# Gate sums between grid lines from VectorE's minimum instead of TensorE matmuls, in a DMA-fed encoder layer

### What does this kernel compute?

```python
def gla_chunked(q, k, v, log_a, strict):
    ...
    cum = jnp.cumsum(log_a.reshape(B, H, N, C, dk), axis=3)
    last = cum[:, :, :, -1:, :]
    q_e = qc * jnp.exp(cum)
    k_e = kc * jnp.exp(-cum)
    k_end = kc * jnp.exp(last - cum)
    scores = jnp.einsum('bhnqd,bhnkd->bhnqk', q_e, k_e)
    ...
    decay = jnp.exp(last[:, :, :, 0, :]).transpose(2, 0, 1, 3)
    def step(state, inp):
        dec, kv_n = inp
        return dec[..., None] * state + kv_n, state
```

### What does the change do?

The 16-column matmuls go, and with them the constant `between` (64 of 480 columns of the constants' transfer). VectorE takes the minimum of the running sums over each line in their place (all log gates are negative, so the minimum is the sum at the line's end), for the four heads at u = 49, and builds the sums between lines by a memset and six small additions. ScalarE's `e_q` moves from u = 48 to u = 49 and takes each head after VectorE's minimum of it; `e_off` moves to u = 50, in place in SBUF; the keys' exponentials move from 49, 50 to 50, 51; the memory query moves from u = 51 to u = 53 on TensorE.

```diff
+                if u == 49:
+                    for h in range(GH):
+                        act.wait_ge(g_half_sums, h + 1)
                         last = act.activation(e_q[:, h].rearrange("p d (r j) -> p (d r) j", j=OC),
...
+                if u == 50:
+                    act.wait_ge(g_off, 1)
+                    act.activation(off.rearrange("p h d i -> p (h d i)"), off.rearrange("p h d i -> p (h d i)"), ACT.Exp,
+                                   scale=1.0 / TAU).then_inc(g_eoff, 1)
-                if u in (49, 50):
-                    for h in (2 * (u - 49), 2 * (u - 49) + 1):
+                if u in (50, 51):
+                    for h in (2 * (u - 50), 2 * (u - 50) + 1):
...
+                if u == 49:
+                    for h in range(GH):
+                        dve.wait_ge(g_cum, h // 2 + 1)
+                        dve.tensor_reduce(half_sums[:, h], ps[:, CUM_BANK[h], :].rearrange("p (g j) -> p g j", j=GW), AX, ALU.min
+                                          ).then_inc(g_half_sums, 1)
+                    link(dve.memset(off.rearrange("p h d i -> p (h d i)"), 0.0))
+                    dve.wait_ge(g_half_sums, GH)
+                    for d, (near, next_, far) in enumerate(((slice(1, 12, 5), slice(2, 8, 5), 3), (slice(4, 15, 5), slice(8, 14, 5), 12))):
+                        s = half_sums[:, :, d * NROW:(d + 1) * NROW]
+                        near, next_, far = off[:, :, d, near], off[:, :, d, next_], off[:, :, d, far:far + 1]
+                        link(dve.tensor_tensor(near, s[:, :, 0:3], s[:, :, 1:4], ALU.add))
+                        link(dve.tensor_tensor(next_, near[:, :, 0:2], near[:, :, 1:3], ALU.add))
+                        last = dve.tensor_tensor(far, next_[:, :, 0:1], near[:, :, 2:3], ALU.add)
+                    last.then_inc(g_off, 1)
...
+                    dve.wait_ge(g_eoff, 1)
...
-                                at = T + (2 * h + d) * 16
-                                mm = pe.matmul(ps[:, 6, at:at + 16], decays, between[:, d, b, :], start=b == 0, stop=b == NT - 1)
...
-                for n, (c, bank, at) in enumerate(((MQ, 4, 51), (NQ, 6, 63))):
+                for n, (c, bank, at) in enumerate(((MQ, 4, 53), (NQ, 6, 63))):
```

More of the change, by code:

```diff
@@ L125 @@
 V_ATTN, V_MEM, V_FFN, V_OUT, V_BGF, V_BGB, V_NQ, V_NK, V_MQ, V_MK, V_COLS = 0, 16, 32, 48, 64, 68, 72, 73, 74, 75, 76
-C_IDENT, C_COLMASK, C_CUM, C_BETWEEN, C_COLS = 0, 128, 160, 416, 480
-C_FOLD, C_FOLD2, C_ONES, C_TO_A, C_TO_OWN, C_ALL = 480, 544, 672, 800, 928, 1056
+C_IDENT, C_COLMASK, C_CUM, C_COLS = 0, 128, 160, 416
+C_FOLD, C_FOLD2, C_ONES, C_TO_A, C_TO_OWN, C_ALL = 416, 480, 608, 736, 864, 992
 ATT = [("mem", 0, 4, 57), ("mem", 1, 5, 58), ("na", 0, 4, 77), ("na", 1, 5, 78), ("na", 2, 6, 87), ("na", 3, 7, 88)]
@@ L223, in build_layer @@
         e_off = squares[:, 1024:1152].rearrange("p (h d c r) -> p h d c r", h=GH, d=2, c=NROW)
+        off = squares[:, 1024:1152].rearrange("p (h d i) -> p h d i", h=GH, d=2)
+        half_sums = squares[:, 1152:1184].rearrange("p (h g) -> p h g", h=GH)
         keys_of = {MK: keys, GKEY: keys, NKEY: na_v[:]}
@@ L263, in build_layer @@
         cum_sums = const[:, C_CUM:C_CUM + 2 * P].rearrange("p (d t) -> p d t", d=2)
-        between = const[:, C_BETWEEN:C_BETWEEN + 64].rearrange("p (d b i) -> p d b i", d=2, b=NT)
         to_A = const[:, C_TO_A:C_TO_A + 2 * TQ].rearrange("p (a m) -> p a m", a=2)
@@ L304, in build_layer @@
         g_q, g_qe, g_scored, g_masked = (sem("g_" + n) for n in "q qe scored masked".split())
+        g_half_sums, g_off, g_eoff = (sem("g_" + n) for n in "half_sums off eoff".split())
         q_dup, qT, q_squared, q_summed, q_rstd, qT_evac = (sem("q_" + n) for n in
@@ L605, in _ @@
                     act.activation(v, v, ACT.Ln, bias=1.0).then_inc(g_soft, 1)
-                if u == 48:
-                    act.wait_ge(g_cum, 2)
-                    act.activation(e_off.rearrange("p h d c r -> p (h d c r)"), ps[:, 6, T:T + P], ACT.Exp, scale=1.0 / TAU)
+                if u == 49:
                     for h in range(GH):
+                        act.wait_ge(g_half_sums, h + 1)
                         last = act.activation(e_q[:, h].rearrange("p d (r j) -> p (d r) j", j=OC),
@@ L1112, in _ @@
                                 decays = la[:, 2 * b + d, h * GK:(h + 1) * GK]
-                                pe.matmul(ps[:, CUM_BANK[h], d * T + b * P:d * T + (b + 1) * P], decays, cum_sums[:, d, :],
-                                          start=True, stop=True)
-                                at = T + (2 * h + d) * 16
-                                mm = pe.matmul(ps[:, 6, at:at + 16], decays, between[:, d, b, :], start=b == 0, stop=b == NT - 1)
+                                mm = pe.matmul(ps[:, CUM_BANK[h], d * T + b * P:d * T + (b + 1) * P], decays, cum_sums[:, d, :],
+                                               start=True, stop=True)
                     mm.then_inc(g_cum, 1)
@@ L1310 @@
     consts[:, C_IDENT:C_IDENT + P] = p[:, None] == p[None]
-    tile_row, rho = p // TQ, np.arange(NROW)
-    for b in range(NT):
-        r_of = 2 * b + tile_row
-        c, r, at = rho[None, :, None], rho[None, None, :], r_of[:, None, None]
-        ends = 0.5 * ((at == c) | (at == r)) + 1.0 * ((at > np.minimum(c, r)) & (at < np.maximum(c, r)))
-        for d, valid in enumerate((c < r, c > r)):
-            lo = C_BETWEEN + (2 * d + b) * 16
-            consts[:, lo:lo + 16] = (ends * valid).reshape(P, 16)
+    tile_row = p // TQ
     halves = [stream(h) for h in range(COLSPLIT)]
```

### What did one profiled run look like?

How to read it: one execution, slowest core, us unless ns; L and a number is a source line. 1 busy time by engine, 2 the same in 40 slices (tenths; PEclk the granted TensorE clock), 3 DMA queues, 4 the chain that set the end, 5 groups by cost and what they waited for, 6 DMA issues and landing times.

```text
span 576.3 us, 5915 instructions; the slowest of 8 cores (571.9 to 576.3 us)
## 1 busy us (share of the span) xinstructions
PE 490.6 (85%) x2392; PEld 231.4 (40%) x2392; DVE 115.2 (20%) x197; ACT 130.2 (23%) x220; POOL 39.0 (7%) x51
## 2 busy tenths in 40 slices
PE   8899999998999999999997787668686666776765
PEld 4688676474555653343332222222121222222221
DVE  3679734517641021020000000000000000000000
ACT  4667433925433240022000000000000000000010
POOL 1022601210301001000000000000000000000000
PEclk9899999999999999999999899998989999999999
DMA  7999999996999999999999999999999999999994
GB/s 228 344 326 336 342 325 342 334 321 237 325 319 348 342 343 347 335 325 337 346 343 326 334 337 339 346 321 347 341 334 342 333 343 336 334 342 322 338 346 172
DMA packets 31464, 188.45 MB, mean 327 GB/s; under 512 B 3213, under 2 KB 3469, under 8 KB 10702
## 3 DMA queue, kind: packets, MB, share of 16 engines
q1 hardware_dynamic: 31280, 187.68, 96.8%
q10 hardware_dynamic: 158, 0.40, 0.3%
HBM read 187.80 MB, written 0.26 MB: 326 GB/s over the span
## 4 chain that ended last, share of the span: by engine, by line
DMA 49%; PE 47%; SPq 1%; DVE 1%; ACT 1%; issue 0%; DVEq 0%; ACTq 0%
DMA raw<-wstream 34%; PE ps L941 17%; PE ps L934 15%; DMA keys_gla<-wstream 11%; DMA A_late<-wstream 4%; PE ps L1006 3%; PE ps L1190 3%; PE ps L948 2%; PE ps L954 1%; PE ps L1113 1%; PE ps L968 1%; PE ps L1125 1%; PE ps L1089 1%; PE ps L1019 1%; DVE w_lo L724 1%; SPq L369 0%
## 5 line engine op out<-in xcount | busy, mean ns | idle before, releaser
L941 PE MATMUL ps<-raw,x1T_s 128*64 128x512 f32 x384 | 92.9, 604 | 31.1 <-DMA raw<-wstream 31.0
L746 DVE TENSOR_TENSOR hT_s<-ps,silu_g 128x256 f32<-128x256 f32 x11 | 4.7, 425 | 298.3 <-PE ps L948 298.3
L941 PEld LDWEIGHTS ps<-raw,x1T_s 128*64 128x64 f32 x384 | 23.6, 136 | 91.1 <-DMA raw<-wstream 61.1
L934 PE MATMUL ps<-w_hi,A_hi 128*128 128x512 f32 x128 | 53.3, 416 | 4.4 <-DVE w_lo L724 3.7
L724 DVE TENSOR_TENSOR w_lo<-raw,w_hi 128x1024 fp32r<-128x1024 f32 x38 | 49.8, 1315 | 33.9 <-ACT w_hi L498 33.8
L934 PE MATMUL ps<-w_lo,A_hi 128*128 128x512 f32 x128 | 50.7, 396 | 0.0
L934 PE MATMUL ps<-w_hi,A_lo 128*128 128x512 f32 x128 | 50.6, 395 | 0.0
L498 ACT ACTIVATE w_hi<-raw 128x1024 fp32r<-128x1024 f32 x38 | 39.9, 1060 | 23.6 <-PE ps L934 16.5
L941 PE MATMUL ps<-raw,own_x 128*64 128x512 f32 x160 | 39.5, 606 | 0.0
L701 ACT ACTIVATE gate_f<-ps,stat 128x512 f32<-128x512 f32 x11 | 7.6, 687 | 116.3 <-PE ps L941 116.3
L934 PEld LDWEIGHTS ps<-w_hi,A_hi 128*128 128x128 f32 x128 | 24.3, 190 | 17.2 <-DVE w_lo L724 6.5
(11 more groups left out here) (201 smaller groups left out, 516.1 us busy)
## 6 DMA issues: line engine op xcount, KB each, us to landing
raw<-wstream SPq DMA_DIRECT2D x112, 1024.0 KB, 28.2
w_late<-wstream SPq DMA_DIRECT2D x18, 1024.0 KB, 20.2
A_late<-wstream SPq DMA_DIRECT2D x12, 1024.0 KB, 23.1
stage<-wstream SPq DMA_DIRECT2D x10, 1024.0 KB, 32.9
keys_gla<-wstream SPq DMA_DIRECT2D x7, 1024.0 KB, 32.2
k_e<-wstream SPq DMA_DIRECT2D x7, 1024.0 KB, 32.3
memory<-wstream SPq DMA_DIRECT2D x6, 1024.0 KB, 32.6
stage<-memT SPq DMA_DIRECT2D x3, 512.0 KB, 12.5
```

The costliest lines, as they stand in the source:

```text
L934: mm = pe.matmul(ps[:, BANK[c] + t, :], tokens(2 * q + k, part, t), w[:, s, k, :], start=q == 0 and k == 0 and n == 0, stop=q == 7 and k = ...
L941: mm = pe.matmul(ps[k * TQ:(k + 1) * TQ, bank, :], stationary(k), raw[slot[u // 2]][:, 2 * (u % 2) + k, :], start=first, stop=last)
```

### What were the times without the change?

| | |
|---|---|
| median of 3 runs | 577.47 us |
| the profiled execution: its own time | 578.17 us |
| its span on the slowest core (core 2) | 576.3 us |
| spans of the 8 cores | 571.9 to 576.3 us |
| busy share: TensorE, VectorE, ScalarE | 85%, 20%, 23% |
| chain that ended last, by engine | DMA 49%, TensorE 47% |
| queue of SyncE (the stream): share of 16 engines' span | 96.8% |

### What was predicted before the run?

The DMA stream of tiles was taken as the bound; removing its pause (4.3 us on core 2, 2.8 or 1.7 on core 4) brings the span from 576.3 to 572.8, the median from 577.47 to 574.0 us, range 572.8 to 577.4.

### What happened to the run time?

The kernel now needs 0.63% less time.

The changed kernel takes 573.69 us (median of 4 runs, 572.55 to 574.28), the kernel before beside it 577.41 us. The ratio is 0.9937, with a 95% interval of 0.9916 to 0.9958: 3.7 us faster, 2.4 to 4.9 by the interval. Some executions of any kernel here, before or after, take some per cent longer with cores at a lower granted clock, and the ratios and means leave these out. The profiled execution took 574.28 us; its longest span is that of core 4, 572.0 us, where it was core 2's with 576.3.

What follows compares the result with a forecast made beforehand.

Steps and rivals of the forecast that it cites:

- The pause is what can be given back: Weight stream at 125 to 140 us: its slowdown, 4.3 us on core 2 and 2.8 on core 4, is the only gain.
- the sum: Tiles 34 to 37 all issue within their limits, the last with 1.3 us to spare; 3.5 us less than 576.3.
- The end by core: End of the span: core 2 at 572.0 us, core 4 between 572.2 and 573.3; 572.8 taken.
- TensorE, 1.9 us a block of running sums: Units 46 and 47: without the 16-column matmuls each block takes 1.9 us instead of 3.6, 3.4 saved in all.
- The rival that gave TensorE less: Removed matmuls were partly free; only a quarter of 3.4 us returns, tile 37 goes at 138.0, 574.5 us; chance 0.05.
- Tile 35 right behind tile 34: Unit 49's copy, ahead of the exponentials, lets tile 35 issue at 123.6 us behind tile 34's 123.5, some 8 us earlier.
- VectorE's additions: After the first block: two minima 1.4 us, memset and six additions 1.4, then ScalarE's exponential of the sums 0.5.
- Tile 36 and tile 37: Issued at 130.6 us after units 50 and 51, and at 135.4 after the keys' second product, instead of 135.75 and 138.99.
- Its limits: Latest issues without a pause for tiles 34 to 37: 127.4, 130.5, 133.6, 136.7 us, each 5.2 us ahead of landing.
- It only shrinks: VectorE's chain runs later than reckoned, tile 37 goes at 138.5 us, 1.8 us stay lost, 575.8 us; chance 0.20.
- The end does not follow: The stream later loses what it gains at 130 us, so the time stays at 577.5 us; chance 0.13.
- Slower: VectorE's dependent chain holds tile 37 longer than the old waits; 8 us late costs 2.4 us, 579.9 us; chance 0.07.

Runs made afterwards that it cites:

- h1: Kernel before with half of tiles 22, 24, 26 and 28 not loaded (2.1 MB less), fourth chip: 585.25 us, ratio 1.0000 to the kernel before.
- h2: Changed kernel with half of tiles 22, 24, 26 and 28 not loaded (2.1 MB less), fourth chip: 581.59 us, ratio 0.9920 to the kernel before.
- e4: Changed kernel with twenty more linked products on VectorE ahead of the queries' eight, second chip: 589.74 us, ratio 1.0082 to the kernel before.
- e1: Kernel before with only the exponentials moved behind ScalarE's copy of unit 49, all matmuls kept, second chip: 584.56 us, ratio 0.9987 to the kernel before.
- e3: Changed kernel with five more linked products on VectorE ahead of the queries' eight, second chip: 585.47 us, ratio 1.0007 to the kernel before.
- c_before: Kernel before, unchanged, profiled on the third chip as the base there: ratio 1, with 26.6 us from tile 33's landing to tile 41's.
- h3: Kernel before with the exponentials moved behind the copy of unit 49 and the same 2.1 MB not loaded, fourth chip: 584.83 us, ratio 0.9976.
- e2: Changed kernel with the copy of unit 49 put back behind the steps awaiting the gate sums, second chip: 584.85 us, ratio 1.0000 to the kernel before.
- e2b: Changed kernel with the copy of unit 49 put back behind the steps awaiting the gate sums, repeated on the third chip: ratio 0.9975.

### Why was the prediction right or wrong, by its steps?

- *The pause is what can be given back.* Shown where the pause is large: with the bytes left out, earlier issues alone gave back 4.2 us between the landings and 4.3 in the time (h1, h2), and e4 turns the sign. On the first chip 2.7 us came back between tile 33 and tile 41, in the mean of the cores; the sum took 4.3 us (core 2) and 2.8 (core 4) from windows, and by the landings these two got 4.4 and 2.3. The two executions differ by a further 1.7 us after tile 41 (415.3 to 417.8 us from there to the end, by core, in before, 413.9 to 416.3 in after). No step of the prediction makes that, and whether a part of it belongs to the change stays open. That 3.5 us forecast and 3.7 measured lie so close is thus partly luck.
- *The end by core.* This step missed: core 2 was to end at 572.0 us and ended at 567.3. The slowest span, 572.0 against 572.8, came from another core, and that it fits is luck as far as the core goes.
- *TensorE, 1.9 us a block of running sums.* 1.98 and 2.00. The rival that gave TensorE less falls here: the 32 matmul instructions that went, 16 in a unit, were worth 3.6 - 2.0 = 1.6 us a unit, 0.10 us each. The reason shows in the trace of before: each comes with a weight load of its own, and the loads of that stretch start every 0.11 us, for 16 columns as for 128. The Trainium skill ("TensorE: Matmul & The Clock Gate", section "Back-to-back issue gap") gives 25 ns for an isolated matmul of 1 to 64 columns, a quarter of what one was worth here, load included; the measurement decides.
- *Tile 35 right behind tile 34.* 0.83 us behind, in after and in e1. I had 0.1, though an issue alone takes 0.33 us; what holds it the rest was not looked for, and it costs nothing.
- *VectorE's additions.* Two minima 1.29 us for 1.4; memset and six additions 1.14 for 1.4, 0.15 to 0.19 us each, with 0.02 us ahead of those that wait for the one before; the exponential 0.31 for 0.5. The price from PSUM, which no row of before showed, is 0.65 us a minimum, against 0.68 from SBUF. The Trainium skill ("VectorE: DVE Perf Modes", section "The TRN2 errata — SBUF-src ops pay a fixed extra latency per instruction") counts 120 cycles and one for each element at 0.96 GHz from PSUM, so an estimate of 0.66 us for 512: the trace agrees.
- *Tile 36 and tile 37.* Counted from tile 33, 10.4 for 10.8 and 15.2 for 15.6 us. The wait ahead of unit 55 was 0.60 us for 0.8.
- *The rivals.* "It only shrinks" needed a longer VectorE chain, and the chain was shorter. "The end does not follow" is refuted by e4 and by h2 against h1. "Slower" is a real mechanism: e4 is it, with tile 37 9.2 us later. The point where it begins was not found: e3, 2.3 us later, decides nothing.
- *What the prediction did not see* is that its gain holds for one backlog. It took 9.7 us from tile 33's issue to landing, on one core of one execution, as a fact of the kernel. On the other chips this is 12.0 to 14.5 us (c_before), the margins of all four tiles are that much larger, and the change is worth 0.16 to 0.22%. Its limits also took 5.2 us from issue to landing for all four tiles, from tile 35 on one core, where tile 37 took 5.8 to 6.9 on the eight cores of before; so tile 37 had less than the 1.3 us to spare that the sum gave it. It also took the parts of the change as a sum: where the backlog is large either half alone gave as much time as the whole, as far as the intervals tell; where it is small, in h3 and h2, both were needed.

Open: e1 and e2 were not run on a chip of the first kind, so the share of each half in the 3.7 us is not known there; h3 speaks for about half each, with a wide interval. Why the chips' streams differ was not settled. No version that was run beats the changed kernel by more than the intervals; the page's DMA row of after stands at 9 from the second slice to the last but one.

### What carries over to other kernels?

In a kernel that a stream bounds, price a change by the issue times of the few tiles that come late against the landing of the tile ahead of them, not by the busy time that it saves: 3.2 us off TensorE and 2.4 us more on VectorE's path did not tell the gain by themselves. A queue's backlog is part of the sum, and it differs between chips; work it out on more than one core, and expect a gain of this kind to be smaller where the stream is slower. Two causes of one pause can hide each other, so undo each alone and both together before one is given the credit.

### What did the runs show of the hardware?

- Chips differ: the same kernel takes 577.4 us on one and 585.2 to 586.3 on three others, with the same issues relative to tile 33, from a stream of 3.12 or 3.15 us a tile of 1.049 MB.
- Of the seven small instructions on VectorE, those that wait for the one ahead start 0.02 us after its end: the chain of after shows no price of the wait beyond that, where I had allowed up to 0.24 us each. The 20 linked products of e4 stand 0.02 us apart as well.
- A wait can cost TensorE more than its own length. Its granted clock fell from 1.00 to 0.50, the lower of its two levels (1.2 in place of 2.4 GHz), on all eight cores of e4 while it stood idle for 9.4 us, and on four cores of e2b and five of e2 behind an idle time of 2.52 us. In the kernel after, which has no such wait there, it is 1.00 on all cores from 125 to 140 us.
